# Norm sums of squares moved into the first step of the next product, and a pair of FFN steps taken out of the loop

## The diff under test

The matmuls of a norm's sum now come one by one ahead of the k tiles of the next product's first step: tile k - 1 ahead of k tile k, and the last two ahead of the last k tile. ScalarE alternates rounding an activation tile with squaring one, where before it rounded six first. For the query product ScalarE rounds the next weight slot between the roundings and squares of tile 5, where before it did so after the root; for the FFNs that stays where it was, after `norm_squares`. The first two FFN steps are written out ahead of the loop on TensorE; the loops of the other engines stay whole.

```diff
-            def norm_squares(i, v=None):
-
-                for k in range(0 if v is None else 6):
-                    x_high1(v, k)
+            def norm_squares(i, v=None, early=None):
+
                 for k in range(KT):
-                    if k >= 6 and v is not None:
+                    if v is not None:
                         x_high1(v, k)
+                    if k == 5 and early is not None:
+                        next_slot(early)
                     if i == 0:
                         wait_job(act, ("xt", k))
...
-            norm_squares(2, XV["qin"])
+            norm_squares(2, XV["qin"], PL.first["q"])
...
-                if n % 8 == 0:
+                if n % 8 == 0 and n:
                     next_slot(PL.first["q"] + n // 8)
...
                 s0, v = PL.first[f"gu{layer}"], XV[f"ffn{layer}"]
-                with pe.Fori(0, FT // 2) as i:
+                pe.wait_ge(step_d, PL.taken[s0][1] - 2)
+                features(s0, v, check=False, parts=norm_beside(1 + 2 * layer))
+                pe.wait_ge(step_d, PL.taken[s0 + 1][1] - 2)
+                features(s0 + 1, check=False)
+                with pe.Fori(1, FT // 2) as i:
                     for j in range(2):
                         pe.wait_ge(step_d, PL.taken[s0 + j][1] - 2 + 2 * i)
-                        features(s0 + j, v if j == 0 else None, dyn=2 * i, check=False)
+                        features(s0 + j, dyn=2 * i, check=False)
...
+            def norm_part(i, k):
+
+                if k == 0:
+                    begin(("rms", i))
+                pe.wait_ge(sq_ready, 8 * i + k + 1)
+                pe.matmul(bank(6), c_("ones"), square_buffer(i)[:, k % 2, :], start=k == 0, stop=k == KT - 1
+                          ).then_inc(sq_used if k < KT - 1 else job_done, 1)
+
+            def norm_beside(i):
+
+                def part(k):
+                    if k:
+                        norm_part(i, k - 1)
+                    if k == KT - 1:
+                        norm_part(i, k)
+                return part
...
             product("o", XV["y"])
-            norm_sum(1)
             ffn(0)
...
-            norm_sum(2)
...
             for i in range(4):
-                features(PL.first["q"] + i, XV["qin"] if i == 0 else None, parts=lambda k: qk_part(8 * i + k))
+                features(PL.first["q"] + i, XV["qin"] if i == 0 else None,
+                         parts=norm_beside(2) if i == 0 else lambda k: qk_part(8 * i + k))
...
             product("ao", XV["attn"])
-            norm_sum(3)
             ffn(1)
```

More of the change, by code:

```diff
@@ L2487, in _ @@
                 ins.then_inc(job_done, 1)
-            norm_sum(0)
+            for k in range(KT):
+                norm_part(0, k)
             pe.wait_ge(rows_in, 16 * (len(ROWS_A) + len(ROWS_B) + 2))
```

## The computation

```python
def rms_norm(x, g, eps=NORM_EPS):
    xf = x.astype(jnp.float32)
    y = xf * lax.rsqrt(jnp.mean(xf * xf, axis=-1, keepdims=True) + eps)
    return (y * g.astype(jnp.float32)).astype(x.dtype)

def swiglu_ffn(h, w_gu, w_down):
    gate, up = jnp.split(h @ w_gu, 2, axis=-1)
    return (jax.nn.silu(gate) * up) @ w_down
...
    x = x + rwkv7_time_mix(h, ...)                 # then norm 1 and FFN 0
    x = x + swiglu_ffn(rms_norm(x, g_ffn[0]), ...) # then norm 2 and the query product
    x = x + diff_attention(h, ...)                 # then norm 3 and FFN 1
```

## Baseline

| | |
|---|---|
| time, median of 3 runs | 2244.77 us (2243.22 to 2253.79) |
| profiled execution, its own time | 2259.35 us |
| its span in the profile | 2257.5 us |
| TensorE matmul busy | 2030.8 us, 90% |
| ScalarE, VectorE, GpSimd busy | 816.4, 794.1, 774.9 us |
| mean granted TensorE clock | 0.946 of full speed |
| chain that ended last | TensorE 79%, VectorE 7%, ScalarE 5%, issue 4%, GpSimd 3% |

### One profiled run, no edit

One profiled execution on the slowest core, in us unless ns is written; L12 is line 12 of the kernel. 1 busy time (PEld: TensorE's weight loads), 2 busy tenths in 40 slices (PEclk: granted clock), 3 DMA queues, 4 the chain that ended last, 5 costly groups with the idle time before them and its releaser, 6 DMA issues.

```text
span 2257.5 us, 36581 instructions
## 1 busy us (share of the span) xinstructions
PE 2030.8 (90%) x15556; PEld 1559.9 (69%) x15556; DVE 794.1 (35%) x1186; ACT 816.4 (36%) x1056; POOL 774.9 (34%) x644
## 2 busy tenths in 40 slices
PE   5997976668999999989999899999998999969897
PEld 3666766544778888866577578888887876748664
DVE  5576433324322221025666442222002123252233
ACT  6765132232243432132256434343123222242232
POOL 3353322210334444334421134444444432234430
PEclk8998999985999999999999899999999998989999
DMA  4111000020223332312111023333223311122110
GB/s 152 56 50 61 2 4 4 4 61 9 75 75 93 93 101 94 102 58 82 58 55 38 19 75 93 95 92 106 89 84 94 94 46 48 38 79 77 55 56 37
DMA packets 190706, 147.09 MB, mean 65 GB/s; under 512 B 6888, under 2 KB 188351, under 8 KB 190576
## 3 DMA queue, kind: packets, MB, share of 16 engines
q1 hardware_dynamic: 190576, 145.18, 21.0%
HBM read 143.06 MB, written 2.10 MB: 64 GB/s over the span
## 4 chain that ended last, share of the span: by engine, by line
PE 79%; DVE 7%; ACT 5%; issue 4%; POOL 3%; DMA 1%; SPq 0%; ACTq 0%; DVEq 0%
PE psum L2402 21%; PE psum L2404 19%; PE psum L2403 19%; PE psum L2557 4%; POOL w_lo L1081 2%; DVE X_lo L1744 2%; ACT w_hi L1202 1%; PE psum L2478 1%; PE psum L2408 1%; PE psum L2843 1%; PE psum L2782 1%; PE psum L2856 1%; PE psum L2773 1%; PE psum L3044 1%; PE psum L3027 1%
## 5 line engine op out<-in xcount | busy, mean ns | idle before, releaser
L1081 POOL TENSOR_TENSOR w_lo<-weight_raw,w_hi 128x256 fp32r<-128x256 f32 (+5 forms) x588 | 703.4, 1227 | 1254.8 <-ACT w_hi L1202 1254.7
L2402 PE MATMUL psum<-X_hi,w_hi 128*128 128x512 f32 x1528 | 634.5, 415 | 52.6 <-DVE X_lo L1744 33.4
L2404 PE MATMUL psum<-X_hi,w_lo 128*128 128x512 f32 x1528 | 607.5, 398 | 0.0
L2403 PE MATMUL psum<-X_lo,w_hi 128*128 128x512 f32 x1528 | 607.0, 397 | 0.0
L2402 PEld LDWEIGHTS psum<-X_hi,w_hi 128*128 128x128 f32 x1528 | 294.4, 193 | 162.4 <-issue 85.7
L1202 ACT ACTIVATE w_hi<-weight_raw 128x2048 fp32r<-128x2048 f32 (+2 forms) x134 | 249.4, 1862 | 347.4 <-PE psum L2404 336.6
L2403 PEld LDWEIGHTS psum<-X_lo,w_hi 128*128 128x128 f32 x1528 | 294.8, 193 | 66.0 <-issue 8.5
L2404 PEld LDWEIGHTS psum<-X_hi,w_lo 128*128 128x128 f32 x1528 | 293.6, 192 | 64.4
L1793 DVE TENSOR_TENSOR sgate<-rt,psum 128x512 f32<-128x512 f32 x44 | 30.2, 687 | 320.5 <-PE psum L2404 320.5
L2402 PE MATMUL psum<-hb_hi,w_hi 128*128 128x512 f32 x352 | 136.9, 389 | 0.0
L2403 PE MATMUL psum<-hb_lo,w_hi 128*128 128x512 f32 x352 | 136.9, 389 | 0.0
(11 more groups left out here) (454 smaller groups left out, 2599.7 us busy)
## 6 DMA issues: line engine op xcount, KB each, us to landing
weight_raw<-in_ffn_w_gu SPq DMA_DIRECT2D x88, 512.0 KB, 4.9
weight_raw<-in_l_w_in SPq DMA_DIRECT2D x45, 512.0 KB, 4.7
weight_raw<-in_ffn_w_down SPq DMA_DIRECT2D x40, 512.0 KB, 3.6
weight_raw<-in_kv_w SPq DMA_DIRECT2D x16, 512.0 KB, 4.4
weight_raw<-in_l_w_out SPq DMA_DIRECT2D x16, 512.0 KB, 4.3
weight_raw<-in_rw_w_k SPq DMA_DIRECT2D x8, 512.0 KB, 6.9
weight_raw<-in_rw_w_r SPq DMA_DIRECT2D x8, 512.0 KB, 4.1
weight_raw<-in_rw_w_v SPq DMA_DIRECT2D x8, 512.0 KB, 4.0
```

The lines of the kernel that those rows point to most:

```text
L1081: ins = pool.tensor_tensor(l, r, h.bitcast(F32), ALU.subtract)
L2402: pe.matmul(ps, wh, xh, start=start, stop=False, skip_group_check=True)
L2403: pe.matmul(ps, wh, xl, start=False, stop=False, skip_group_check=True)
L2404: return pe.matmul(ps, wl, xh, start=False, stop=stop, skip_group_check=True)
```

## Measured

The kernel needs nearly the same time, 0.41% more.

The changed kernel takes 2255.64 us (median of 20 runs, 2247.56 to 2263.83), the kernel before 2247.38 us in as many runs beside it. The ratio is 1.0041, with a 95% interval of 1.0029 to 1.0052: slower by some 9 us, inside half a per cent. The profiled execution of the changed kernel took 2260.48 us; its span is 2258.7 us, against 2257.5 before.

What follows compares the result with a forecast made beforehand. The prediction took TensorE to set the time (90% of the span). From 2244.8 us it added 15.4 lost at the two FFNs and took off 7 gained at the query norm: 2253 us, range 2246 to 2260.

Steps and rivals of the forecast that it cites:

- FFN, size of the delay: Second step of each FFN: weights rounded after the norm's later end, TensorE idles 7.5 us, step about 4.9 us later.
- The gain that the forecast set against it: First FFN step: the norm's waits go, so the step ends near 633.5, a gain of about 2.5 us.
- FFN, the clock: Behind each FFN stall: TensorE at half clock for some 5.5 us, losing 2.8 us more; without it about 2247 us.
- the forecast's way to clearly slower: Half clock lasts the whole second FFN step, 5.4 us lost instead of 2.8 twice, giving 2258; slower in all 0.28.
- The query norm: Query product: weights rounded early, start near 990.3, low half and rope load 5 to 8 us earlier; gain about 7 us.
- the FFN terms: At both FFN norms: later second step plus half clock, about 7.7 us lost each, both 15.4.
- the query term: At the query norm: gain of about 7 us from the earlier product, low half and rope load.

## Afterwards

### Why the prediction was right, and which of its terms were off

The forecast was 2253 us from 2244.8, a loss of some 8 us: two FFN norms that lose 7.7 us each and a query norm that gains 7. Measured were 2255.64 us against 2247.38, ratio 1.0041.

**Main cause.** A step's weights are rounded by ScalarE to a high half, GpSimd subtracts that to get the low half, and TensorE waits for the low half before it starts the step. In the changed kernel the norm's sum of squares ends only in the last tile of an FFN's first step. ScalarE rounds the second step's weights behind the root of that sum. In the trace the root starts at 630.29, a table load of 1.28 us and the rounding follow it and end at 634.20 (632.29 + 1.91), the low half ends at 638.78 (634.28 + 4.50), and TensorE, done with the first step, idles 7.29 us until 638.93; at the second FFN it idles 7.28 us. Where the order alone was changed, at the query norm, by putting its rounding back behind the root, TensorE idled 6.86 us on the low half there too, and the stretch from the first FFN's last matmul to the second FFN grew from 328.4 to 337.5 us (ratio to the kernel before 1.0068, 1.0047 to 1.0090).

**What the order is worth at the FFNs.** With the rounding moved ahead of the root at both FFNs, the stalls were gone and the kernel took 2238.77 us, ratio 0.9946 to the kernel before (0.9922 to 0.9969). From the last matmul of the product before it to its down product, each FFN took 250.2 and 250.1 us, against 251.8 and 252.2 before and 259.3 and 259.4 after the change. Each FFN is thus 9.1 and 9.3 us shorter than in the changed kernel. Of these, 6.5 and 6.3 lie ahead of the third step and go with the rounding: that step starts 32.4 us after the last matmul of the product before, not 39.0 and 38.7. The other 2.6 and 3.0 us lie in the later steps and have another source: that kernel also had the first two steps of ScalarE's loop written out, and with them 42 of the 44 table loads of 1.28 us in the two FFNs were gone. At the first FFN every second of these steps had waited for a low half behind such a load. No run took the loads out alone, so their part is read from the traces. Since the third step starts at 31.5 us in the kernel before, spreading the sum gained nothing at the FFNs even without the stall; in this form it lost about 1 us each.

**The rounding had no need to wait.** Its data were there: in the kernel with the early rounding it ran 8.3 us after the start of the last matmul of the product ahead (627.96 after 619.71), in the changed kernel 19 us after it (632.29 after 613.34). It stood behind the root in ScalarE's program, and the root waited for TensorE. The Trainium skill, "TensorE: Matmul & The Clock Gate", section "Architectural detail: the array is 16× 32×32, not 1× 128×128", says that ScalarE's queue is strictly first in, first out; the trace agrees, with the rounding at 632.29, behind the root at 630.29.

**FFN, size of the delay.** Forecast: the second step 4.9 us later than before. Measured from the last matmul of the product ahead: 25.6 us after the change (613.34 to 638.93) against 20.6 before (615.51 to 636.08), so 5.0 us. The gain that the forecast set against it is real too: the first step and its norm took 2.4 us less, since the waits ahead of and within the sums are gone.

**FFN, the clock.** Forecast: half clock for 5.5 us behind each stall, 2.8 us lost. The clock did fall to 0.50, for some 5.0 us at the first FFN and 4.5 at the second, but the term was a little too large: the FFN stretches grew by 7.5 and 7.2 us, of which 5.0 is the delay, so 2.5 and 2.2 us remain for the clock. The half clock did not last the whole step, which was the forecast's way to clearly slower; it read 0.98 over the 6.3 us from 643.7 on.

**The query norm.** Forecast: 7 us gained, from a product that starts near 990.3 instead of after the norm, and from a rope load that comes 5 to 8 us earlier. The mechanism was right and the size too large. The product did start 3.6 us after the last down matmul, as put down (986.75 to 990.3). From the last matmul of the first down product to the product ahead of FFN 1, four kernels with the old query norm took 338.6, 335.5, 334.2 and 335.7 us (mean 336.0), three with the new one 328.4, 330.6 and 330.4 (mean 329.8): 6.2 us. The 7 was taken from one profile, in which the rope load took 7.2 us to land; in the trace with only the pair written out it took 5.6, and the rotation behind it waited 2.68 us instead of 4.28; that is 1.6 us which the change did not have to gain. The query norm changed alone was timed at 0.9990 (0.9967 to 1.0012), which does not resolve a gain of this size; the traces do. With its rounding put back behind the root the gain was gone (337.5 us in that stretch).

**What was not the cause.** TensorE's written-out pair of steps: alone it left both FFNs at 251.8 and 252.2 us, and two timings gave 1.0023 (1.0001 to 1.0045) and 0.9992 (0.9970 to 1.0014). The norm passes between the split matmuls: they stand in the kernel with the early rounding as well, where the stalls are gone.

**The sum.** Over the three traces with the FFN norms changed and the rounding late, the first FFN is 7.4 us longer than in the four without (means 259.2 and 251.8), the second 7.5 us (259.8 and 252.2); less 6.2 at the query norm that is 8.7 us. The ratio 1.0041 on 2247.38 is 9.2 us, with an interval of 6.5 to 11.7. That the forecast came within 1 us of this is in part luck: the FFN terms were 0.5 us too large together, the query term 0.8, and the two cancel. With the FFN norms changed alone 14.9 us were to be expected by the stretches, ratio 1.0066; measured was 1.0052 (1.0033 to 1.0071).

### What to carry to other kernels

When a reduction is spread through a step to hide its waits, its end moves to the end of that step, and so does all that stands behind it in each engine's program, needed or not. Before such a move, list what follows the reduction's last consumer on that engine; here two FFNs lost about 7.5 us each with a weight rounding of 1.9 us behind a root, and 6.3 to 6.5 us of each came back with the rounding ahead of it. A stall is also paid for afterwards: each one of 7.3 us brought some 5 us at half clock, which cost 2.2 to 2.5 us more. And an edit can do more than it is meant to: the kernel with the early rounding was faster than the one before partly through table loads that were gone, in steps that the rounding did not touch, so compare those stretches as well.

### What the runs showed of the hardware

TensorE's clock also fell around an idle of 2.94 us, ahead of the query product in the changed kernel, where the forecast had put down nothing for it; around the 1.36 us in the kernel with the early rounding it did not. Windows of the changed kernel and of that one:

```profile
995.70:1001.00 5.30, 5.30 (x15) 3.85 (x16) 2.57 (x6) 2.36 (x5) 0.00 (x0) 0.69 0.10 31
```

```profile
648.00:660.00 12.00, 10.64 (x48) 8.44 (x46) 2.67 (x4) 3.07 (x3) 8.61 (x2) 1.00 0.32 87
```

The mean of 0.69 over 5.3 us is a stretch at half clock and one at full: split matmuls stand 0.43 us apart until 998.4 and 0.23 us from 999.76 on. Putting the norm's float32 passes between the split ones cost next to nothing beyond their own time: a tile with its norm matmul takes 2.24 us (614.92 to 617.16), and six split matmuls at 0.227 us (1.36) leave 0.88 for the norm matmul's two records. In the kernel before, where the sums stand alone, such records start 0.43 us apart, which is 0.86 for two.

In ScalarE's FFN loop of the changed kernel, table loads of 1.28 us stand ahead of 11 of the roundings and ahead of 11 of the Silus in each FFN. In the kernel whose first pair of steps is written out on ScalarE there is one load in each.
